# Halved and reordered weight splits in a two-block fp32 transformer kernel

**Trace summary.** The page is one execution under the profiler, slowest core; times in us unless marked ns, Lnnn a source line. Parts: engine busy times, 40 slices in busy tenths (PEclk is TensorE's granted clock), DMA queues, the critical chain, the costliest instruction groups (busy, mean ns, idle before and its releaser), DMA issues.

```text
span 2075.0 us, 38597 instructions
## 1 busy us (share of the span) xinstructions
PE 2062.4 (99%) x16378; PEld 2012.5 (97%) x16378; DVE 1658.9 (80%) x2441; ACT 1056.2 (51%) x1274; POOL 248.4 (12%) x176
## 2 busy tenths in 40 slices
PE   9999999999999999999999999999999999999998
PEld 9999999999999999979999999999988999989998
DVE  8887897778789778898986668767798996758764
ACT  6886354356754434355445445434346545445442
POOL 0112065000006500001201001100000300000100
PEclk9999999999999999999999999999999999999999
DMA  7563544554234455544545435445544555435543
GB/s 264 194 196 140 181 183 181 172 212 151 102 143 183 158 198 208 183 162 144 202 183 180 166 144 183 177 167 205 183 175 151 185 183 182 183 134 179 183 159 119
DMA packets 58300, 361.95 MB, mean 174 GB/s; under 512 B 6736, under 2 KB 9360, under 8 KB 21136
## 3 DMA queue, kind: packets, MB, share of 16 engines
q1 hardware_dynamic: 58128, 359.48, 48.4%
HBM read 358.37 MB, written 1.08 MB: 173 GB/s over the span
## 4 chain that ended last, share of the span: by engine, by line
PE 96%; DVE 2%; ACT 1%; issue 0%; DMA 0%; POOL 0%; SPq 0%; DVEq 0%; ACTq 0%
PE acc L631 79%; PE acc L630 7%; PE acc L742 1%; PE acc L740 1%; PE acc L741 1%; DVE w_lo L1170 1%; PE acc L945 1%; PE pA L994 1%; ACT w_hi L2030 0%; DMA raw<-in_wide 0%; PE pC L788 0%; PE pB L1018 0%; PE pA L1080 0%; PE pD L1105 0%; PE pB L1080 0%
## 5 line engine op out<-in xcount | busy, mean ns | idle before, releaser
L631 PE MATMUL acc<-in_hi,w_hi 128*128 128x256 f32 x4656 | 1303.9, 285 | 2.7 <-issue 1.5
L631 PE MATMUL acc<-in_hi,w_lo 128*128 128x256 f32 x4656 | 1293.2, 283 | 0.1
L631 PE MATMUL acc<-in_lo,w_hi 128*128 128x256 f32 x4656 | 1230.6, 283 | 0.0
L631 PEld LDWEIGHTS acc<-in_hi,w_hi 128*128 128x128 f32 x4656 | 892.7, 192 | 6.1 <-issue 3.4
L631 PEld LDWEIGHTS acc<-in_hi,w_lo 128*128 128x128 f32 x4656 | 892.4, 192 | 0.6 <-DVE w_lo L1500 0.3
L1170 DVE TENSOR_TENSOR w_lo<-raw,w_hi 128x2048 fp32r<-128x2048 f32 (+1 forms) x349 | 758.0, 2173 | 153.7 <-ACT w_hi L2030 152.7
L631 PEld LDWEIGHTS acc<-in_lo,w_hi 128*128 128x128 f32 x4656 | 855.3, 192 | 1.2 <-issue 1.0
L2030 ACT CAST w_hi<-raw 128x2048 fp32r<-128x2048 f32 (+1 forms) x349 | 630.1, 1807 | 266.0 <-PE acc L631 257.4
L2635 POOL TENSOR_TENSOR in_lo<-arena,in_hi 128x256 fp32r<-128x256 f32 (+1 forms) x112 | 119.6, 1068 | 1213.0 <-ACT in_hi L2492 511.5
L1814 DVE SCALAR_TENSOR_TENSOR arena<-arena,cols 128x256 f32<-128x256 f32 x480 | 200.4, 488 | 0.0
L2645 POOL TENSOR_TENSOR arena<-arena 128x256 f32<-128x256 f32 x44 | 96.4, 2191 | 378.8 <-ACT arena L2313 378.8
(11 more groups left out here) (289 smaller groups left out, 1591.8 us busy)
## 6 DMA issues: line engine op xcount, KB each, us to landing
raw<-in_wide SPq DMA_DIRECT2D x285, 1024.0 KB, 4.8
raw<-in_narrow SPq DMA_DIRECT2D x64, 704.0 KB, 4.0
arena<-cs_rows SPq DMA_DIRECT2D x16, 256.0 KB, 4.8
arena<-in_mem SPq DMA_DIRECT2D x3, 1024.0 KB, 6.9
x<-in_x SPq DMA_DIRECT2D x4, 256.0 KB, 6.1
raw<-in_wide SPq DMA_DIRECT2D x2, 512.0 KB, 5.6
tables<-in_tables SPq DMA_DIRECT2D x1, 1024.0 KB, 16.8
arena<-cs_rows SPq DMA_DIRECT2D x16, 64.0 KB, 5.5
```

The lines of the kernel that those rows point to most:

```text
L631: return mm(outs[m], w[:, k, at], moving[:, c, :], start=start, stop=stop)
```

**Timings so far.**

| quantity | before |
|---|---|
| time, median of 3 (lowest to highest) | 2076.76 us (2076.5 to 2077.23) |
| profiled execution, its own time | 2076.76 us |
| span of the profiled execution | 2075.0 us |
| PE busy | 2062.4 us (99%) |
| PEld busy | 2012.5 us (97%) |
| DVE busy | 1658.9 us (80%) |
| ACT busy | 1056.2 us (51%) |
| POOL busy | 248.4 us (12%) |
| mean granted TensorE clock | 0.999 |

**Task.**

```python
def first_block(x, ...):
    for layer in range(2):
        if layer == 0:
            x = x + _mamba2_mixer(_rms_norm(x, a_norm[0]), ...)      # xbc, z, ssm_out
        else:
            k_sh, v_sh = _shared_kv(x, kv_norm, w_kv, positions)     # att_k, att_v
            x = x + _dilated_mixer(_rms_norm(x, b_norm[0]), ...)     # att_q, att_o
        x = x + _conv_ffn(_rms_norm(x, ffn_norm[layer]), ...)        # up_a, down
    return _rms_norm(x, final_norm)

def second_block(x, mem, ...):
    h = x
    for l in range(2):
        u = rms_norm(h, norm_mix_g[l])
        h = h + mixer_sublayer(u, ...)   # glu, ret_q, ret_k, ret_v, ret_g, gates, ret_out, conv_out, mix
        h = h + memory_cross_attention(rms_norm(h, norm_xattn_g[l]), mem_n, ...)   # mem_k, mem_q, mem_v, mem_o
        h = h + conv_ffn(rms_norm(h, norm_ffn_g[l]), ...)                          # up_b, down
    return rms_norm(h, norm_final_g)
```

**Change tried.** It alters when and in what pieces the w_hi and w_lo of units are made; the products stay the same.

- Eight units (`stepped`: ssm_out + 2, att_k + 0, att_o + 2 and + 3, and in each of two layers glu + 0 and mix + 2) are split in two halves, each with its own semaphore step. For ssm_out the halves are those of the contraction, for the others those of the output columns. TensorE begins such a unit when its first half is there.
- att_o + 2 is no longer split ahead: both engines split it at the usual spot, in the first turn of att_o.
- In `norm` VectorE takes the reciprocal and scales half of x before it splits the third unit, and scales the other half after it; ScalarE takes the root before it splits the third unit, and casts `xn` before it splits the fourth. In `cross` the split of the third unit moves behind the root and the reciprocal, and on VectorE behind the first query too.
- In `project` on VectorE the parameter `early` puts the unit's own work ahead of the split of unit + 2: now for all units of att_o, mix and mem_o (their stepped units only in mix), conv_out, ret_q, ret_k and up_b.
- Some small ScalarE and VectorE work (angles, one copy of an attention head) moves by a step or two.

```diff
@@ -198,7 +198,17 @@
     base_of = lambda name: [s.base for s in segs if s.name == name]
-    elsewhere = (base_of("att_o")[0] + 2,)
+    stepped = {g: n + 2 for n, g in enumerate(sorted(
+        [base_of("ssm_out")[0] + 2, base_of("att_k")[0], base_of("att_o")[0] + 2, base_of("att_o")[0] + 3]
+        + base_of("glu") + [b + 2 for b in base_of("mix")]))}
+    split_behind = [b + 2 for b in base_of("mix")]
+
+    def halves_of_unit(g, buf):
+
+        if g == segs[2].base + 2:
+            return buf[:, 0:WIDE // 2], buf[:, WIDE // 2:]
+        both = buf[:].rearrange("p (k m n) -> p k m n", k=DC, m=2)
+        return both[:, :, 0, :], both[:, :, 1, :]
     col, ncol = column_names()
@@ -599,7 +609,10 @@
                     g = seg.base + j
-                    if g:
+                    if g in stepped:
+                        pe.wait_ge(half_hi, stepped[g])
+                        pe.wait_ge(half_lo, stepped[g])
+                    elif g:
                         pe.wait_ge(hi_ready, u + (seg.base + 1))
@@ -655,6 +668,9 @@
                         for m in range(tiles):
+                            if g in stepped and m == 1:
+                                pe.wait_ge(hi_ready, g + 1)
+                                pe.wait_ge(lo_ready, g + 1)
                             for k in range(nk):
@@ -691,6 +707,9 @@
                                     pe.wait_ge(gin_ready, second_half)
+                                if g in stepped and m * nk + k == tiles * nk // 2:
+                                    pe.wait_ge(hi_ready, g + 1)
+                                    pe.wait_ge(lo_ready, g + 1)
                                 product(m, k, hi, in_hi, start=k == 0 and not (halves and j % 2))
@@ -1166,6 +1185,13 @@
                 n = sizes[g]
+                if g in stepped:
+                    a, b, c = (halves_of_unit(g, v) for v in (w_lo[g % RAW], raw[g % RAW], w_hi[g % HI]))
+                    dve.wait_ge(half_hi, stepped[g])
+                    tt(a[0], b[0], c[0], ALU.subtract).then_inc(half_lo, 1)
+                    dve.wait_ge(hi_ready, g + 1)
+                    tt(a[1], b[1], c[1], ALU.subtract).then_inc(lo_ready, 1)
+                    return
                 dve.wait_ge(hi_ready, u + (seg.base + 1))
@@ -1175,7 +1201,7 @@
-            def project(name, first=None, second=None, steps=None, last_first=False, between=False, nth=None, behind=0, at=6):
+            def project(name, first=None, second=None, steps=None, early=False, nth=None, behind=0):
@@ -1185,9 +1211,9 @@
                     late = nth is not None and fixed and u < max(2, behind)
-                    ahead = between or last_first and fixed and u == seg.units - 1
-                    mine = not late and seg.base + j + 2 not in elsewhere
-                    if mine and not ahead:
+                    ahead = (early or (fixed and u == seg.units - 1)) and (
+                        seg.base + j + 2 not in stepped or seg.base + j + 2 in split_behind)
+                    if not ahead and not late:
                         split(u + 2, seg, j + 2)
@@ -1203,9 +1229,9 @@
                             split(u + 3, seg, j + 3)
-                        elif u == at:
+                        elif u == (7 if early else 6):
                             split(9, seg, 9)
-                    if mine and ahead:
+                    if ahead and not late:
                         split(u + 2, seg, j + 2)
@@ -1332,7 +1358,7 @@
                 marks = {"pair": 1 if twice or final else 0.5, "deep": 1, "feat": 2}[kind]
-                seg = project(name, first_and_last, second, steps={v_order: marks}, last_first=True)
+                seg = project(name, first_and_last, second, steps={v_order: marks}, early=kind == "feat")
                 E.passed(sum_ready, 1 + DC)
@@ -1367,9 +1393,10 @@
                 seg, half = take.next(), NORM_PIECES // 2
+                reciprocal_std(rstd[:])
+                scaled(name, x, rstd, xn, val_ready, range(DC // 2))
                 split(2, seg, 2)
-                reciprocal_std(rstd[:])
-                scaled(name, x, rstd, xn, val_ready)
+                scaled(name, x, rstd, xn, val_ready, range(DC // 2, DC))
                 scale_unit(seg, nth, 0)
@@ -1656,7 +1683,7 @@
                         tt(f_h[:, j % 2, :], f_s[:, j % 2, :], banks[0], ALU.mult).then_inc(acc_free, 1)
-                    project("up_b", first, second, steps={v_order: 2, silu_ready: 1}, between=True, nth=5 + 3 * l, behind=8, at=7)
+                    project("up_b", first, second, steps={v_order: 2, silu_ready: 1}, early=True, nth=5 + 3 * l, behind=8)
                     E.passed(inh_ready, FC)
@@ -1743,7 +1770,6 @@
                 att_recip(7, 1)
-                split(2, take.next(), 2)
                 att_low(6)
@@ -1763,14 +1789,14 @@
                     E.settle()
-                if j == 2:
+                if j == 1:
                     for part in TURN_PARTS:
                     E.settle()
-                if j == 4:
+                if j == 2:
                     E.mark(ts(k, r2, float(np.float32(np.pi)), -float(np.float32(2 * np.pi)), ALU.is_gt, ALU.mult))
@@ -1863,7 +1889,7 @@
                         qk_half[:] = o, take.base(), 8 * l + 2 * o
-                        project(n, rotary, lambda u, j, banks: conv_tap(l, u // 2 + o) if j % 2 == 0 else None)
+                        project(n, rotary, lambda u, j, banks: conv_tap(l, u // 2 + o) if j % 2 == 0 else None, early=True)
@@ -1932,7 +1958,7 @@
                         tt(y, y, gate[:, bass.ds(u * 2, 2), :], ALU.add).then_inc(val_ready, 1)
-                    project("conv_out", mixed, steps={v_order: 1}, last_first=True)
+                    project("conv_out", mixed, steps={v_order: 1}, early=True)
                     E.passed(inh_ready, 4)
@@ -1971,14 +1997,12 @@
                     q = take("mem_q")
-                    split(2, q, 2)
                     reciprocal_std(rstd[:])
                             x_max(l, u - 2)
-                        if u:
-                            split(u + 2, q, u + 2)
+                        split(u + 2, q, u + 2)
                         if u >= 2:
@@ -2027,6 +2051,11 @@
                     act.wait_ge(unit_done, u + (seg.base - HI + 1))
+                if g in stepped:
+                    a, b = (halves_of_unit(g, v) for v in (w_hi[g % HI], raw[g % RAW]))
+                    copy(a[0], b[0]).then_inc(half_hi, 1)
+                    copy(a[1], b[1]).then_inc(hi_ready, 1)
+                    return
                 copy(w_hi[g % HI][:, 0:n], raw[g % RAW][:, 0:n]).then_inc(hi_ready, 1)
@@ -2052,8 +2081,7 @@
                         return
-                    if seg.base + j + 2 not in elsewhere:
-                        split(u + 2, seg, j + 2)
+                    split(u + 2, seg, j + 2)
                     if use and not (isinstance(u, int) and u < lag):
@@ -2085,10 +2113,10 @@
                 seg = take.next()
+                roots()
                 split(2, seg, 2)
-                roots()
+                high_parts(xn, chunk0, NORM_PIECES, DC // NORM_PIECES, val_ready)
                 split(3, seg, 3)
-                high_parts(xn, chunk0, NORM_PIECES, DC // NORM_PIECES, val_ready)
@@ -2324,7 +2352,7 @@
                             norm_root()
-                        if layer == 1 and j == 5:
+                        if layer == 1 and j == 3:
                             act.wait_ge(ang_v, 1)
@@ -2422,8 +2449,8 @@
                 att_norm(7, 0)
+                att_high(6)
                 att_norm(7, 1)
-                att_high(6)
                 for part in range(3):
@@ -2575,12 +2602,9 @@
                     q = take("mem_q")
-                    split(2, q, 2)
                     norm_root()
-                    split(3, q, 3)
                     for u in range(4):
-                        if u >= 2:
-                            split(u + 2, q, u + 2)
+                        split(u + 2, q, u + 2)
                         if u >= 2:
```

**Outcome.** The edit cost 0.65% of the run time.

| quantity | before | changed |
|---|---|---|
| median time | 2076.63 us (4 executions) | 2089.88 us (4 executions) |
| lowest to highest | 2075.76 to 2077.23 us | 2089.56 to 2091.43 us |
| ratio | | 1.0065, 95% interval 1.0048 to 1.0083 |
| profiled execution, its own time | 2076.76 us | 2091.13 us |
| span of the profiled execution | 2075.0 us | 2089.3 us |

The change costs 13.25 us by the medians. VectorE and ScalarE do as much as before. The span grew by 14.3 us: TensorE is busy for 5.9 us more with the same number of matmuls, and idle for the rest. GpSimd's time grew by 9.2 us.

What follows compares the result with a forecast made beforehand. The prediction took TensorE, 99% busy, to bound the kernel. From 2076.8 us it added 4.5 for entries and 1.5 for att_o, less 0.5 for halves, giving 2082.3; it said 2081.8 us, range 2076.0 to 2086.5.

Steps and rivals of the forecast that it cites:

- main mechanism: At stage entries, VectorE idles until the root with the reciprocal first, and its later work comes late: 4.5 us together.
- The idle time: Into up_b, VectorE stands idle before the root for about 1.5 us that it does not idle now.
- the loss per entry: At a stage entry like up_b, TensorE loses about 0.9 us.
- the slack of the fourth unit: Into up_b, the fourth unit's w_lo ends at 1254.67 and TensorE wants it at 1255.29: 0.6 us.
- Five entries: up_a of layer 1, glu twice and up_b twice lose time alike, estimated at 4.5 us together.
- The same reading: Entries of up_a 0 and att_k get their root before VectorE is free, and lose nothing.
- the additions ahead of the splits: At every residual they free VectorE sooner and waits vanish: about 2074.5 us; chance of over 0.2% faster 0.12.
- The halves: Most halved units stand where TensorE does not wait, so get nothing; the sum counts 0.5 us of gains.
- 1.5 us more waiting: At att_o, the third unit's late split falls before the first residual addition, with VectorE busy until the next stage: 1.5 us.

**Why the prediction was wrong in size and range, and right in direction.**

The prediction said 2081.8 us, at most 2086.5, for a change that went from 2076.63 to 2089.88 us (ratio 1.0065). It called the change slower, and its main mechanism was there, but it counted 5 of the 13 us (its own sum came to 2082.3 us, and it gave no reason for saying half a microsecond less).

**The main cause** is the new order at the entries into a stage. With the order in norm put back alone, the kernel took 2083.70 us; with only that order changed in the kernel before, it took 2083.42 us against 2077.26. Both say about 6 to 7 of the 13 us. It is lost where a new stage begins (an entry): in up_a of layer 1, in the first glu and in both up_b. Where the sums of squares end behind the whole first unit, VectorE used to make the third unit's w_lo (2.3 us) while it waited for the root. Now it idles 1.68 us, then takes the reciprocal and half of the scaling first, and the third unit's w_lo ends 0.6 us after TensorE wants it.

```profile
1254.45 1.75 DVE L1373 RECIPROCAL rstd<-std 128x256 f32<-128x256 f32 x1 [1.68 <-ACT std L2094]
```

**The idle time was forecast (1.5 us), the loss per entry was not (0.9 forecast, 1.5 measured).** This is the term that was mis-sized. The prediction followed the slack of the fourth unit only. The third unit is late as well, by 0.67 us, since the reciprocal (1.75 us) and four scalings (1.67 us) now stand ahead of it. The rows of the kernel before had it: the root ends at 1244.29, and with 1.75 and 1.67 us of other work and 2.28 us of its own behind that, the third unit's w_lo ends at 1249.99, where TensorE wants it at 1243.77 + 5.76 = 1249.53. Both units make TensorE stop (0.67 and 0.39 us), and each stop makes it 0.23 us later than its gap: 0.90 and 0.62 us. ScalarE too makes the fourth unit's w_hi only behind the casts of xn.

**Five entries were counted, four pay.** With the new order alone, no step shows at the entry into glu of the second layer. There the sums stand in the middle of the first unit, and the kernel before had VectorE busy until well past the root (which ended at 1431.96):

```profile
1431.50 0.46 ACT L2066 ACTIVATE std<-pA,cols 128x256 f32<-128x256 f32 x1
...
1430.26 4.49 DVE L1170 TENSOR_TENSOR w_lo<-raw,w_hi 128x2048 fp32r<-128x2048 f32 x2
1434.66 1.74 DVE L1347 RECIPROCAL rstd<-std 128x256 f32<-128x256 f32 x1
```

So the new order only exchanges work there. The same reading was made rightly for up_a of layer 0 and att_k.

**The work put ahead of the splits was priced at nothing, and costs 4.1 us.** The prediction named the additions ahead of the splits only as a way to a faster kernel, and did not price the same order in the other stages. With VectorE's order in project and the angles put back, nine steps of 0.2 to 0.7 us vanished from the trace: at the end of both up_a, in down of layer 1, in ret_q, ret_k and mem_o. Each is a w_lo that now starts behind 2 to 4 us of other work while TensorE has under 6 us to a unit. The 0.7 us in down go with the moved angle work, by their place; that was not run by itself. At the end of up_a the later w_lo also falls on GpSimd's multiplication, which takes 1.92 us in place of 0.74 (TensorE waits there for the w_lo, which ends at 371.77):

```profile
370.16 1.61 DVE L1196 TENSOR_TENSOR w_lo<-raw,w_hi 128x1408 fp32r<-128x1408 f32 x1
...
370.44 1.92 POOL L2669 TENSOR_TENSOR arena<-arena 128x256 f32<-128x256 f32 x1 [3.76 <-ACT arena L2341]
```

Only at att_o did this order help, and by little: with it TensorE stops there for 1.5 and 0.2 us and is 1.0 us late, without it for 2.1 us and is 1.2 us late. The excess in the medians fell by 3.4 us, to 9.8.

**The halves were said to gain 0.5 us; one of them costs 1.0 us, in some executions 2.5.** With ssm_out + 2 in halves VectorE starts 0.9 us sooner, counted from GpSimd's start, than when it must wait for the whole w_hi, and that is on top of GpSimd's in_lo, for which TensorE waits. GpSimd's four took 6.02 us in place of 5.05. With the same halves started late they took 5.05 us and TensorE's wait fell from 1.7 to 0.7 us. The Trainium skill, page "SBUF — State Buffer", section "Who interferes with whom", says that a VectorE instruction with two SBUF inputs contends with a GpSimd instruction that reads SBUF. Its section "SBUF: two separate sides" says that of two such instructions the one that starts first holds the shared pair of ports to its end, and the other is blocked. The traces agree: VectorE's first half ended at 200.05, GpSimd's last in_lo 1.1 us later at 201.17, and VectorE's second half 1.1 us after that at 202.25, so that it took 2.28 us where 1.22 us is usual. The 2.5 us are the executions in which TensorE's granted clock fell to half behind the wait. None of the seven other halves showed a gain in the traces: no step of the difference is a gain.

**att_o was forecast at 1.5 us more waiting and measured 1.0 us.** With att_o put back alone the step of 1.0 us went from the trace, and the excess in the medians fell from 13.25 to 12.2 us. The reading held, that the late split pushes VectorE's work back up to the next stage; the first addition came 1.5 us later. But 0.5 us of that is made up again before the next stage (0.3 us with VectorE's old order in project), so 1.0 us reaches TensorE.

What stays open: the step of 0.31 us before the last heads, how the 4.1 us divide between the order and the angles, and why the clock falls after the long wait in one execution and not in another.

**What to carry to other kernels.**

In front of an engine's wait on another engine put work that is needed soon and is ready now; moving it behind the wait turns it into idle time, and all later work shifts by that idle. Price a reorder by each unit that the waiting engine needs, one after the other, and not by one slack at the end; each stop costs a little more than its gap. When work is started sooner, look first at which engine it will run beside: a sooner start beside the one that ends last makes that one later.

**What the runs showed of the hardware that was not expected.**

- A stop of TensorE costs more than its gap: 48 matmuls of 128 x 256 took 5.99 us behind a wait of 0.67 us and 5.74 us without one, at the entries into both up_b of the changed kernel, and TensorE came out 0.90 us later. The same 0.23 us stand on top of other gaps (0.15 us became 0.38, 0.39 became 0.62, 0.56 became 0.79). 0.16 us of it is that the gap is counted from the modelled end of a matmul; 0.07 us is the second matmul, which starts 0.19 us behind the first in place of 0.12.
- TensorE's granted clock fell to half (1.2 GHz) for 3.4 us right after a wait of 1.7 us at ssm_out in the profiled executions of two kernels, and after a wait of 2.1 us at att_o in that of a third; it stayed at full (2.4 GHz) after the same wait of 1.7 us at ssm_out in two other profiled executions, after one of 1.7 us at att_o in another, and after waits of 1.4 to 1.5 us at att_o in three. So in these traces the length of the wait alone does not tell whether it falls. The fall made the execution about 1.5 us longer.
- VectorE's and GpSimd's element-wise subtractions of two SBUF operands stretch each other, one after the other: VectorE's two halves took 1.6 and 2.3 us (1.2 us each alone), and GpSimd's four took 1.0 us more, with each engine's instruction ending 1.1 us after the other's.
